# Opening of a fused encoder layer on TensorE: row factors of the input made by GpSimd with a power, the input turned over six banks, the first modulation product of the second round issued later

## What was changed

GpSimd makes the row factors: variance, a power of -0.5, and one correction step; VectorE and the square root of ScalarE no longer take part. All eight feature tiles of x are turned through six banks, and the spreading product comes behind them. Three groups of turns of the identity, whose results nobody reads, stand in TensorE's stream (20, 6 and 10 of them). `hT` of tile 0 goes to `a_buf` instead of the space of x. `h_high(t)` begins an even tile when its own `amp` column is there. ScalarE's `first_product(1)` moves from ahead of `h_high(0)` to behind it. The second 8-product rounds themselves and everything behind the opening stay.

```diff
--- before.py
+++ after.py
@@ -239,6 +239,15 @@
         WO_BANK = [2, 3, 0, 1, 4, 5]
         WO_HALVES = [(0, 6, 6), (0, 7, 7), (1, 6, 4), (1, 7, 5)]
 
+        X_BANK = [0, 1, 2, 3, TB[0], OB]
+
+        def x_bank(m):
+            return bank[X_BANK[m % len(X_BANK)]]
+
+        def h_float(t):
+
+            return hT[:, t, :] if t else a_buf[:, 1, :]
+
         def kv_bank(b):
 
             return bank[2 + b][:, :]
@@ -486,11 +495,23 @@
                                          w_hi[:, 0, :, t, :], SUB)
                 ins.then_inc(*((q0_l, 1) if t < KT - 1 else (lo_ready, 2)))
 
+            v, e, r, t = (st[:, m, 0:NB] for m in (1, 2, 3, 4))
+            steps.link(pool.memset(e, -0.5))
+            pool.wait_ge(x_sq, NB)
+            ins = pool.tensor_scalar(v, st[:, 0, 0:NB], 1.0 / D, EPS, MUL, ADD)
+            ins.then_inc(var_ready, 1)
+            pool.wait_ge(var_ready, 1)
+            pool.tensor_tensor(r, v, e, ALU.pow).then_inc(root_ready, 1)
+            pool.wait_ge(root_ready, 1)
+            steps.link(pool.tensor_tensor(t, v, r, MUL))
+            steps.link(pool.tensor_tensor(t, t, r, MUL))
+            steps.link(pool.tensor_scalar(t, t, -0.5, 1.5, MUL, ADD))
+            pool.tensor_tensor(st[:, 5, 0:NB], t, r, MUL).then_inc(x_rstd, 1)
             pool.wait_ge(r_copy, 1)
             pool.wait_ge(xt_done, KT)
             for t in range(KT):
                 pool.wait_ge(xt_out, t + 1)
-                pool.tensor_tensor(hT[:, t, :], xT[:, t, :], a_buf[:, 0, :], MUL).then_inc(xr_pool, 1)
+                pool.tensor_tensor(h_float(t), xT[:, t, :], a_buf[:, 0, :], MUL).then_inc(xr_pool, 1)
                 start_low(t)
 
             low(None, 0, P_MIX + 1)
@@ -576,7 +597,7 @@
             def x_out(m):
 
                 act.wait_ge(xt_done, m + 1)
-                act.activation(xT[:, m, :], bank[m % 4][:, :], ACT.Copy).then_inc(xt_out, 1)
+                act.activation(xT[:, m, :], x_bank(m)[:, :], ACT.Copy).then_inc(xt_out, 1)
 
             def start_high(t):
 
@@ -587,13 +608,14 @@
 
             def h_high(t):
 
+                act.wait_ge((amp_half, amp_done)[t % 2], t // 2 + 1)
+                act.wait_ge(xr_pool, t + 1)
+                act.activation(h_hi[:, t, :], h_float(t), ACT.Identity, bias=mod[:, t:t + 1],
+                               scale=amp[:, 0, t:t + 1]).then_inc(h_h, 1)
                 act.wait_ge(amp_done, t // 2 + 1)
-                act.wait_ge(xr_pool, t + 1)
-                act.activation(h_hi[:, t, :], hT[:, t, :], ACT.Identity, bias=mod[:, t:t + 1],
-                               scale=amp[:, 0, t:t + 1]).then_inc(h_h, 1)
                 if t:
                     act.wait_ge(h_ready, t)
-                act.activation(bank[OB][:, :], hT[:, t, :], ACT.Identity, bias=mod[:, t:t + 1],
+                act.activation(bank[OB][:, :], h_float(t), ACT.Identity, bias=mod[:, t:t + 1],
                                scale=amp[:, 0, t:t + 1]).then_inc(h_f, 1)
 
             def first_product(i):
@@ -604,28 +626,28 @@
                 act.activation(bank[MB][:, :], ada0[:, i * (KT // 2) % RING, 0].rearrange("p s n -> p (s n)"),
                                ACT.Identity, scale=c_act[:, 0, 0:1]).then_inc(ada_begun0, 1)
 
-            x_out(0)
-            root(None, 0, 0, NB, 1, 2)
-            x_out(1)
+            for m in range(4):
+                x_out(m)
             act.wait_ge(x_rstd, 1)
             for b in range(NB):
                 act.activation(a_buf[:, 1, b * P:(b + 1) * P], ident[:, :], ACT.Identity,
                                scale=st[:, 5, b:b + 1]).then_inc(xd_done, 1)
-            for m in range(2, 4):
+            for m in range(4, 6):
                 x_out(m)
             act.wait_ge(xr_done, 1)
-            act.activation(a_buf[:, 0, :], bank[4][:, :], ACT.Copy).then_inc(r_copy, 1)
+            act.activation(a_buf[:, 0, :], bank[5][:, :], ACT.Copy).then_inc(r_copy, 1)
             start_high(0)
             act.wait_ge(par_t, 2)
             for t, (r0, n) in enumerate(((0, ROWS1), (ROWS1, ROWS2))):
                 act.activation(par[:, r0:r0 + n], bank[5][:, (t + 1) * P:(t + 1) * P + n], ACT.Copy).then_inc(par_c, 1)
-            for m in range(4, KT):
+            for m in range(6, KT):
                 x_out(m)
-            first_product(1)
             for t in range(KT):
                 if t == KT - 1:
                     high(None, 0, 1)
                 h_high(t)
+                if t == 0:
+                    first_product(1)
                 if t < KT - 1:
                     start_high(t + 1)
                 if t in (1, 3):
@@ -849,20 +871,30 @@
             pe.wait_ge(const_done, 1)
             pe.wait_ge(c_in, 16)
             pe.transpose(bank[5][:, 0:KT], par_rows[0:KT, 0:P], ident[0:KT, 0:KT]).then_inc(c_t, 1)
+
+            def idle_turns(dst, n):
+
+                for _ in range(n):
+                    pe.transpose(bank[dst][:, 0:P], ident[:, :], ident[:, :])
+
+            idle_turns(X_BANK[-1], 20)
             for b in range(NB):
                 pe.wait_ge(x_in[b], 16)
             for m in range(KT):
-                if m >= 4:
-                    pe.wait_ge(xt_out, m - 3)
+                if m >= len(X_BANK):
+                    pe.wait_ge(xt_out, m - len(X_BANK) + 1)
                 for b in range(NB):
-                    mm = pe.transpose(bank[m % 4][:, b * P:(b + 1) * P], x_nat[:, b, m * P:(m + 1) * P], ident[:, :])
+                    mm = pe.transpose(x_bank(m)[:, b * P:(b + 1) * P], x_nat[:, b, m * P:(m + 1) * P], ident[:, :])
                 mm.then_inc(xt_done, 1)
-                if m == 3:
-                    pe.wait_ge(const_done, 2)
-                    pe.wait_ge(xd_done, NB)
-                    pe.matmul(bank[4][:, :], ones[:, :], a_buf[:, 1, :], start=True, stop=True).then_inc(xr_done, 1)
+
+            pe.wait_ge(ada_begun0, 1)
+            idle_turns(5, 6)
+            pe.wait_ge(const_done, 2)
+            pe.wait_ge(xd_done, NB)
+            pe.matmul(bank[5][:, :], ones[:, :], a_buf[:, 1, :], start=True, stop=True).then_inc(xr_done, 1)
 
             pe.wait_ge(par_in, 16 * 10)
+            pe.wait_ge(r_copy, 1)
             for t, n in enumerate((ROWS1, ROWS2)):
                 pe.transpose(bank[5][:, (t + 1) * P:(t + 1) * P + n], par_rows[0:n, t * P:(t + 1) * P],
                              ident[0:n, 0:n]).then_inc(par_t, 1)
@@ -874,7 +906,9 @@
                     mm = pe.transpose(bank[OB][:, f * P:(f + 1) * P], acc0[:, f * P:(f + 1) * P], ident[:, :])
                 mm.then_inc(red_done, 1)
 
+            pe.wait_ge(xt_out, len(X_BANK))
             mod_turn(0)
+            idle_turns(TB[0], 10)
             pe.wait_ge(xt_out, KT)
             pe.wait_ge(par_c, 2)
             for t in range(KT):
@@ -1237,11 +1271,7 @@
                 dve.tensor_tensor(h_lo[:, t, :], bank[OB][:, :], h_hi[:, t, :], SUB).then_inc(h_ready, 1)
 
             dve.wait_ge(dve_done, steps.n)
-            gemv0(0, range(2))
-            dve.wait_ge(x_sq, NB)
-            variance(NB, st[:, 0, 0:NB], 1.0 / D)
-            from_root(None, 0, 0, NB, st[:, 5, 0:NB], signal=x_rstd)
-            gemv0(0, range(2, KT))
+            gemv0(0, range(KT))
             dve.wait_ge(par_c, 2)
             steps.link(dve.scalar_tensor_tensor(amp[:, 1, :], par[:, PA_B + KT:PA_B + 2 * KT], 1.0,
                                                 par[:, PA_G1:PA_G1 + KT], ADD, MUL))
```

## What the kernel has to compute

```python
# x (1, 512, 1024), c (1, 1024), all float32
def rms_norm(x, gain):
    return x * rsqrt(mean(x * x, axis=-1) + 1e-6) * gain

def reference(x, c, w_ada, b_ada, norm1_gain, w_in, ...):
    mod = silu(c) @ w_ada + b_ada               # w_ada: 1024 x 6144
    sh1, sc1, g1, sh2, sc2, g2 = split(mod, 6)
    h = rms_norm(x, norm1_gain) * (1 + sc1) + sh1
    x = x + g1 * token_mixer(h, w_in, ...)      # w_in: 1024 x 6656; conv branch and windowed attention
    h = rms_norm(x, norm2_gain) * (1 + sc2) + sh2
    return x + g2 * conv_ffn(h, w_up, ...)      # w_up: 1024 x 5504, w_down: 2752 x 1024
```

## The kernel as it stood

| what | value |
|---|---|
| median of the timed runs | 800.89 us |
| profiled execution: its time, its span | 799.81 us, 797.7 us |
| TensorE matmuls busy | 771.5 us, 97% of the span |
| VectorE, ScalarE, GpSimd busy | 64%, 47%, 47% |
| chain that ended last, by engine | PE 84%, DVE 8%, ACT 3% |
| TensorE busy in 22.10 to 26.10 us, and in 40 to 45 us | 3.94 us, 5.00 us |
| TensorE busy in 2.20 to 9.60 us, and in 20.00 to 22.10 us | 0.24 us, 0.00 us |
| DMA rate in 20 to 40 us | 378 to 390 GB/s |

### One profiled run, no edit

How to read it: one execution, slowest core, us unless ns; L and a number is a source line. 1 busy time by engine, 2 the same in 40 slices (tenths; PEclk the granted TensorE clock), 3 DMA queues, 4 the chain that set the end, 5 groups by cost and what they waited for, 6 DMA issues and landing times.

```text
span 797.7 us, 10383 instructions
## 1 busy us (share of the span) xinstructions
PE 771.5 (97%) x3709; PEld 642.1 (80%) x3709; DVE 513.9 (64%) x722; ACT 374.1 (47%) x664; POOL 376.8 (47%) x225
## 2 busy tenths in 40 slices
PE   3899999999999999999999999999999999999997
PEld 3687887788888888878889988888888888888886
DVE  5856886677657776787448699888888898000000
ACT  7664667554754565455444454334444333222220
POOL 1775234435443544445862255455544455444440
PEclk9999999999999999999999999999999999999999
DMA  8945072434343343334232133322333321223411
GB/s 302 385 137 199 12 218 74 157 106 168 97 157 106 128 138 127 133 109 159 90 99 76 53 106 105 105 77 81 105 105 105 105 100 58 94 92 119 132 55 38
DMA packets 83280, 96.03 MB, mean 120 GB/s; under 512 B 2675, under 2 KB 77611, under 8 KB 83243
## 3 DMA queue, kind: packets, MB, share of 16 engines
q1 hardware_dynamic: 79018, 93.44, 34.6%
q10 hardware_dynamic: 4224, 2.10, 0.8%
HBM read 93.43 MB, written 2.10 MB: 120 GB/s over the span
## 4 chain that ended last, share of the span: by engine, by line
PE 84%; DVE 8%; ACT 3%; issue 2%; DMA 2%; POOL 1%; SPq 0%; DVEq 0%; ACTq 0%
PE bank L845 25%; PE bank L847 25%; PE bank L846 25%; PE bank L985 2%; PE bank L1013 2%; DMA ada<-in_w_ada_dram 2%; PE bank L996 2%; DVE bank L1216 1%; DVE pt_lo L1366 1%; DVE acc L1304 1%; POOL w_lo L464 1%; DVE prob L1345 1%; ACT q_st L644 1%; DVE sm L1352 1%; ACT pt_hi L696 0%
## 5 line engine op out<-in xcount | busy, mean ns | idle before, releaser
L845 PE MATMUL bank<-h_hi,w_hi 128*128 128x512 f32 (+1 forms) x760 | 293.6, 386 | 0.0
L846 PE MATMUL bank<-h_lo,w_hi 128*128 128x512 f32 (+1 forms) x760 | 291.3, 383 | 0.0
L847 PE MATMUL bank<-h_hi,w_lo 128*128 128x512 f32 (+1 forms) x760 | 291.1, 383 | 0.0
L457 POOL TENSOR_TENSOR w_lo<-w_raw,w_hi 128x1024 fp32r<-128x1024 f32 x74 | 190.1, 2589 | 188.1 <-ACT w_hi L554 188.1
L464 POOL TENSOR_TENSOR w_lo<-w_raw,w_hi 128x512 fp32r<-128x512 f32 x92 | 130.2, 1438 | 177.3 <-ACT w_hi L554 173.1
L554 ACT ACTIVATE w_hi<-w_raw 128x1024 fp32r<-128x1024 f32 x120 | 122.5, 1052 | 97.6 <-PE bank L847 97.5
L847 PEld LDWEIGHTS bank<-h_hi,w_lo 128*128 128x128 f32 x760 | 142.8, 188 | 28.7
L845 PEld LDWEIGHTS bank<-h_hi,w_hi 128*128 128x128 f32 x760 | 142.9, 188 | 26.9
L846 PEld LDWEIGHTS bank<-h_lo,w_hi 128*128 128x128 f32 x760 | 142.9, 188 | 26.3
L845 PE MATMUL bank<-g_hi,w_hi 128*128 128x512 f32 x176 | 69.2, 393 | 0.0
L847 PE MATMUL bank<-g_hi,w_lo 128*128 128x512 f32 x176 | 68.6, 390 | 0.0
(11 more groups left out here) (187 smaller groups left out, 1056.1 us busy)
## 6 DMA issues: line engine op xcount, KB each, us to landing
w_raw<-in_w_in_dram SPq DMA_DIRECT2D x23, 1024.0 KB, 5.1
w_raw<-in_w_up_dram SPq DMA_DIRECT2D x21, 1024.0 KB, 4.9
ada<-in_w_ada_dram SPq DMA_DIRECT2D x32, 512.0 KB, 5.8
ada<-in_w_ada_dram SPq DMA_DIRECT2D x32, 256.0 KB, 6.4
w_raw<-in_w_down_dram SPq DMA_DIRECT2D x8, 1024.0 KB, 4.7
w_raw<-in_w_o_dram SPq DMA_DIRECT2D x4, 1024.0 KB, 4.9
w_raw<-in_w_down_dram SPq DMA_DIRECT2D x4, 768.0 KB, 4.4
x_nat<-in_x_dram SPq DMA_DIRECT2D x4, 512.0 KB, 5.2
```

The lines of the kernel that those rows point to most:

```text
L457: pool.tensor_tensor(lo_of(n, u), raw(n)[:, :, u * P:(u + 1) * P], hi_of(n, u), SUB).then_inc(lo_ready, 1)
L845: pe.matmul(dst, w_h, rhs_hi, start=first, stop=False)
L846: pe.matmul(dst, w_h, rhs_lo, start=False, stop=False)
L847: return pe.matmul(dst, w_l, rhs_hi, start=False, stop=last)
```

## Forecast, written ahead of the run

TensorE was taken as nearly always busy from about 22 us, so only the first pass's start and its stops for VectorE's sums count: earlier start lost in waits, later round +0.4 to +0.9 us, giving 801.5 us, within 799.7 to 803.1.

## Timing with the edit

The kernel needs nearly the same time, 0.21% less.

The changed kernel took 800.58 us, the median of 22 runs (799.31 to 801.73). The kernel before, in 22 runs beside them, took 802.0 us (799.8 to 805.54), more than the 800.89 of its first three. The ratio is 0.9979, with a 95% interval of 0.9971 to 0.9988: faster by 0.2%, about 1.7 us by the ratio (the two medians differ by 1.4).

A forecast was written before the change was run, and what follows sets the result against it.

The forecast's parts named there:

- the input's turns move nothing: Opening, TensorE: the turned input, the six banks and the identity turns lie ahead of the path and move nothing of it.
- the base: Time of the kernel before, 800.89 us known; a shift of +0.4 to +0.9 us led to the predicted 801.5 us.
- the first round and the start of h: VectorE's first round ends about 1.0 us sooner; h of tile 0 begins at about 19.9 instead of 21.06 us.
- what the moved product costs: First product behind both writes of h: second round begins at 22.1 instead of 21.29, both TensorE stops move +0.85 us.
- GpSimd's power: Row factors on GpSimd: should not bind, with one to two us of slack before h needs them.

## Review

### Why the prediction was wrong

It forecast 801.5 us, a little slower than the 800.89 known, with 0.88 for no change over 0.3%. The time of 800.58 us lies in its range and within its 0.3%, but the direction was missed: measured side by side the change is faster by 0.2%, 0.9979 (0.9971 to 0.9988).

**Main cause of the outcome.** The change is faster mainly because it takes the turning of the second half of x off the way to the second round of sums. In the kernel before, TensorE's turns of the second half of x and the spreading product ahead of them lie on the way to the second round of modulation sums, and they can take twice as long: the 16 turns took 1.91 us in the shortest execution and 3.62 us in another, the spreading product 1.10 and 2.04 us. By these durations they ran at the low clock, though the record of the clock shows 1.00 there. The second round then started at 23.51 instead of 21.29 us. In the change all of x is turned ahead of the spreading product, and the parameters' turns followed at 16.69 us. With the halves put back in the changed kernel (without its identity turns), and with them the four banks and the later copies of tiles 4 and 5, the ratio to before went from 0.9966 (0.9953 to 0.9979) to 0.9998 (0.9985 to 1.001), and its trace had the spreading product at 2.05 us, the 16 turns at 2.78 and the second round at 24.68 us. That the other long executions of before are of this kind rests on this run and on the spread of the times (799.8 to 805.54 us before, 799.31 to 801.73 with the change); one of them was traced.

The turns in one go are needed for the gain, but aren't enough. Alone in the kernel before they gave 0.9997 (0.9984 to 1.0009): ScalarE's copies of tiles 4 and 5 came into their place (TensorE waited 1.63 us for them), and the first pass, at the low clock, held up the second sum, ready at 28.16 us and turned at 29.30. With the copies moved ahead as well the ratio was 0.9985 (0.9972 to 0.9998). Row factors on VectorE instead of GpSimd cost the changed kernel without identity turns about 0.2% (0.9988, 0.9977 to 0.9998, against 0.9966, 0.9953 to 0.9979, measured on two chips; the intervals just overlap). How the rest of the gain divides is open.

**A part that isn't the opening's.** Time less span was 2.08 to 2.21 us in 82 executions of the kernel before and 1.75 to 1.84 in the 22 of the change: 0.33 us of the 1.4 between the medians. From the turn of the third sum to the end it was 760.3 us in five traces of the changed kernel and its variants and 760.4 to 760.5 in five of the kernel before and its variants. The prediction had nothing for either; no run shows the cause. What is left for the opening is, as an estimate from these numbers, 0.9 to 1.0 us.

**Step that failed: the input's turns move nothing.** The prediction put the turned input, the six banks and the identity turns ahead of the path. In the one execution it read that holds for VectorE's first round, whose sums were ready at 18.76 us, behind the last turn of x at 18.1. It does not hold even there for the start of the second round:

```profile
15.22 1.10 PE L863 MATMUL bank<-a_buf,ones 128*128 128x512 f32 x2 [1.90 <-ACT a_buf L612]
16.16 1.91 PE L858 MATMUL bank<-ident,x_nat 128*128 128x128 f32 x16
...
18.27 0.39 ACT L621 ACTIVATE par<-bank 128x98 f32<-128x98 f32 x2 [0.49 <-PE bank L867]
18.54 2.08 ACT L579 ACTIVATE xT<-bank 128x512 f32<-128x512 f32 x4
```

The parameters are turned behind x; ScalarE waited 0.49 us for them, then worked without a gap to the first product of the second round at 20.45 us, for which VectorE in turn waited 0.49 us. In another execution of the same kernel, of 802.94 us, these turns ended at about 20 us, ScalarE waited 2.30 us for the parameters, and the first product of the second round came at 22.66 us. So the term that the prediction put at nothing held the second round back by up to 0.49 us in the one execution, and by 2.2 us more in the other (23.51 against 21.29 us).

**Step that failed: the base.** The durations were read from an execution of 799.81 us, the shortest of what became 22 runs with a median of 802.0. Against that one the span of the changed kernel's profiled execution is 0.2 us shorter, with weights that landed 0.64 us earlier. At equal landing it would be about 0.4 us longer, an estimate, which is the lower end of the +0.4 to +0.9 us that the prediction added up. So its sum fits the execution it read, and the other 21 executions are all longer than that one.

**Right: the first round and the start of h.** VectorE's first round was to end 1.0 us sooner. From its first product it took 6.78 us instead of 7.73, 0.95 us less. h of tile 0 began at 19.10 instead of 21.06 us, where 19.9 had been forecast; 0.64 us of that is the earlier landing of the weights in this execution (first product at 10.39 instead of 11.03 us).

**Right: what the moved product costs.** The second round was to start about 0.85 us later. It started at 21.30 us against 21.29, with weights that had landed 0.64 us earlier, so 0.65 us later at equal landing, an estimate. TensorE waited for the low part of tile 0 (0.39 us) and for the sum (1.57 us), as forecast. With that product put back ahead of h (and the identity turns kept), the second round started at 19.82 us, the span was 796.2 us instead of 797.5, and the ratio to before was 0.9947 (0.9931 to 0.9962) instead of 0.9979. The change hides this loss behind its gain.

**Not seen: what the moved product gives.** Behind h it lets the first pass start 1.1 us ahead of the second round. With the identity turns taken out, the first pass ran at 0.50 of the clock from 21 us to past 26, and the second sum was still turned 0.18 us after it was ready. In the kernel before, at the low clock, it was turned 1.08 us after (30.21 and 31.29 us). So the loss is the price of slack that executions at the low clock use. In this kernel the price was higher than what it bought, as the ratio with the product put back shows.

**GpSimd's power.** It was said not to bind, and did not: the power took 1.03 us and the whole chain 10.29 to 12.72 us, while TensorE was still at turns until the spreading product at 14.88.

**The identity turns.** They are not what makes the change faster: without them it took 799.99 us, ratio 0.9966 (0.9953 to 0.9979), against 0.9979 (0.9971 to 0.9988) with them. Added alone to the kernel before they gave 0.9978 (0.9965 to 0.9991), which is as much as the whole change and not explained by one trace: it showed the first 16 turns of x in 1.94 us instead of 3.65, but a low clock again at the spreading product (2.04 us) and in the first pass, and the second 16 turns in 2.44 us, between the 1.91 and 3.62 of the two traces without identity turns.

The two levels of the clock fit what the Trainium skill says in "TensorE: Matmul & The Clock Gate", Part 1, What's actually happening: the clock has two levels, and how many matmuls run at the low one differs between executions of one kernel. The runs here agree: recorded at 1.00 and 0.50, and 16 turns of the same data in 1.91 us in one execution and 3.62 in another.

### What to carry to other kernels

Read more than one execution before a change in the opening is costed: if the profiled one is the shortest of its kernel, work that seems to have slack may be on the path in many of the others. Follow each engine's short waits too: 0.49 us in brackets was the sign here that the turns of x were on the way to the second round. Keep TensorE's small turns off the way to a chain of another engine, or give that chain slack; but look at what an early start is waited away on, since here one ScalarE instruction moved back ahead of h was worth 0.3%, more than the whole change. And when a span is a constant plus one point of the trace, as here the turn of the third sum plus 760.3 to 760.5 us, follow that point first, and check the time outside the span beside it, which here was a fifth of the gain or more.

### What the runs showed of the hardware

- Work that is there only to keep the clock up can miss. In the changed kernel the 20 identity turns ran from 2.62 to 6.47 us, TensorE then stood idle until 9.07, and the input's turns met the low level:

```profile
5.00:6.00 1.00, 1.00 (x9) 1.00 1.03 361
6.00:7.00 1.00, 0.46 (x5) 1.00 1.01 406
7.00:9.00 2.00, 0.00 (x0) 1.00 1.01 365
9.00:12.00 3.00, 2.93 (x14) 0.51 1.09 383
```

  (the changed kernel: stretch, length, busy time and matmuls of TensorE, granted clock, share and rate of the DMA). The same 20 turns in the kernel before were followed by 1.89 us of idle time, and there the input's first 16 turns took 1.94 us; with the product put back ahead of h, by 1.66 us, and all 32 took 3.69. But in these two executions the 20 turns themselves took 4.53 us instead of 3.85, so the clock had risen later, and whether the length of the gap or the time of the rise decides is not shown.
- A power on GpSimd over 128x4 values took 1.03 us, where its multiplications over as many values took 0.20 us.
- The record of the granted clock showed 1.00 in the first 16 turns of x in the kernel before although they took 3.65 us; the durations told of the low level, the record did not. A mean clock of 1.00 is therefore no proof of a fast execution: with the turns of x in halves nine executions had it, from 800.43 to 802.98 us.
